# A 16-head windowed attention stage: query tiles projected in group order, two groups' scores and maxima placed beside the last query units, values in banks of their own

### Which function is being tuned?

```python
qkv = h @ w_qkv                                    # 16 query heads, 2 key/value heads, head size 64
q = rms_norm(q, q_gain); k = rms_norm(k, k_gain)
scores = einsum("bcqkgd,bcskd->bckgqs", q, k_band) * (HEAD_DIM ** -0.5)   # own chunk of 64 + 1 before
scores = where(valid, scores - slope * dist, NEG_INF)
m = maximum(max(scores, axis=-1), sink)
p = exp(scores - m)
denom = sum(p, axis=-1) + exp(sink - m)
o = einsum("bckgqs,bcskd->bcqkgd", p / denom, v_band)
x = x + o.reshape(bsz, s, 1024) @ w_o
x = x + square(relu(rms_norm(x, g) @ w_up)) @ w_down      # next stage
```

### Which lines change?

Queries are projected in the order of the groups (units 0, 1, 4, 5, 2, 3, 6, 7) and evicted straight into their tile; both gains and the factor 1/8 go into keys and norms. Norms of queries are made for two groups at a time, from one bank. The scores of the first group stand in TensorE's program after query unit j = 6, those of the second after j = 8, those of the third behind the last unit; the first two groups' maxima and the first group's exponentials stand within the query loops of VectorE and ScalarE. Each group has its own output bank and its own split, and a unit of the output projection waits for its group alone. Scores use banks 5 and 6 in turn. The copies of the residual by token move from VectorE to ScalarE.

```diff
-WO_EARLY = 4
 GROUP_ORDER = (0, 2, 1, 3)
+Q_ORDER = [2 * g + j for g in GROUP_ORDER for j in (0, 1)]
+S_BANKS = (5, 6)
+T_BANKS = ((2, 3), (4, 7), (5, 6), (1, 7))
+O_BANK = (1, 0, 4, 0)
...
-                    t.wait_ge(v_tok, 1)
-                nc.tensor.matmul(PS[:, (7, 5)[i // 4], 2 * i:2 * i + 2], QS[i % 2][:, :], blk[:, 0:P:RH], start=True, stop=True)\
+                    t.wait_ge(rq_rt, 1)
+                p = Q_ORDER[i]
+                nc.tensor.matmul(PS[:, 7, 2 * p:2 * p + 2], QS[i % 2][:, :], blk[:, 0:P:RH], start=True, stop=True)\
                     .then_inc(q_ss, 1)
 
             first_units_product(t, 2, u0, a0, h_operand(0, L), L, (n_lo, KD * NORM["qkv"]))
@@ -1731,44 +1734,50 @@
...
-                if j == 2:
+                if j == 3:
                     t.wait_ge(n_ri, 2 * NORM["qkv"] + 2)
                     nc.tensor.matmul(PS[:, 6, L:L + 1], RIN[:, RH:L], ident[:, 0:1], start=True, stop=True)
                     t.wait_ge(k_sq, 1)
                     nc.tensor.matmul(PS[:, 6, 0:L], blk, QKS[:, :], start=True, stop=True).then_inc(k_ss, 1)
-                elif j == 3:
+                elif j == 4:
                     t.wait_ge(v_ok, 1)
                     nc.tensor.transpose(PS[:, 5, 0:P], VF[:, 0:P], ident)
                     nc.tensor.transpose(PS[0:RH, 5, P:2 * P], VF[:, P:L], ident).then_inc(v_tr, 1)
-                if j >= 4:
-                    token_sums(j - 4)
-                if j in (5, 8):
-                    x_by_token_pe(t, j // 8)
-            token_sums(6)
-            token_sums(7)
+                if 3 <= j <= 7:
+                    token_sums(j - 3)
+                if j == 6:
+                    x_by_token_pe(t, 0)
+                    scores_pe(t, 0)
+                elif j == 8:
+                    x_by_token_pe(t, 1)
+                    scores_pe(t, 1)
+            for i in range(5, 8):
+                token_sums(i)
+            scores_pe(t, 2)
...
-                nc.scalar.activation(QS[i % 2][:, :], QR[i % 3][:, :], ACT.Square).then_inc(q_sq, 1)
-                nc.scalar.activation(Q[:, i], QR[i % 3][:, :], ACT.Copy, scale=VT[:, V_QS:V_QS + 1]).then_inc(q_gained, 1)
+                nc.scalar.activation(QS[i % 2][:, :], Q[:, Q_ORDER[i]], ACT.Square).then_inc(q_sq, 1)
 
             def query_roots(b):
 
-                act.wait_ge(rq_sc, b + 1)
-                heads = slice(8 * b, 8 * b + 8)
-                nc.scalar.activation(RQ[:, heads], RQ[:, heads], ACT.Sqrt, bias=VT[:, V_EPS:V_EPS + 1], scale=1.0 / RH)\
+                act.wait_ge(q_ss, 4 * b + 4)
+                act.wait_ge(q_eps, 2)
+                nc.scalar.activation(by_batch(RQ[:, :], b), by_batch(PS[:, 7, 0:NQ], b), ACT.Sqrt, bias=RT[:, 0:1])\
                     .then_inc(rq_rt, 1)
...
+                if j == 7:
+                    query_roots(0)
+                if j < 9:
+                    sp.upto(ahead(u))
                 copy_lo(act, u, a, n, TMP[a % 2][:, 0:n])
...
-                    nc.scalar.copy(RT[:, :], PS[:, 6, L:L + 1]).then_inc(rt_act, 1)
                 elif j == 5:
                     act.wait_ge(v_tr, 1)
                     nc.scalar.copy(VTOK[:, 0], PS[:, 5, 0:P])
                     nc.scalar.copy(VTOK[0:RH, 1], PS[0:RH, 5, P:2 * P]).then_inc(v_tok, 1)
-                if j >= 3:
-                    queries(j - 3)
-            queries(7)
-            query_roots(0)
+                elif j == 7:
+                    x_by_token_act(act, 0)
+                if j >= 2:
+                    queries(j - 2)
+                if j == 8:
+                    exponentials_act(act, 0)
             query_roots(1)
+            x_by_token_act(act, 1)
...
+            def queries(j):
+                evict(j, Q[:, Q_ORDER[j - 2]], None)
+
+            for j in range(9):
+                if j == 7:
+                    query_norms_dve(dve, 0)
+                    softmax_dve(dve, 0)
+                elif j < 7:
+                    sp.upto(ahead(u0 + j))
                 if j == 0:
                     norm_inverse(dve, "qkv")
                     evict(0, QK[:, :], k_own)
                 elif j == 1:
                     evict(1, VF[:, :], v_ok)
                 else:
-                    if j >= 5:
-                        dve.wait_ge(q_gained, j - 4)
-                    evict(j, QR[(j - 2) % 3][:, :], None)
-                if j == 4:
+                    queries(j)
+                if j == 2:
+                    nc.vector.tensor_scalar(NSNK[:, :], VT[:, V_SNK:V_SNK + NQ], -1.0, None, ALU.mult).then_inc(q_eps, 1)
+                elif j == 4:
                     dve.wait_ge(k_rt, 1)
                     dve_ch.step(nc.vector.reciprocal(QKR[:, :], QKR[:, :]))
                     dve_ch.wait()
                     for kv in two:
                         rows = half_rows(kv)
-                        m = nc.vector.scalar_tensor_tensor(K2[rows, kv], QK[rows, :], VT[rows, V_KG:V_KG + 1],
+                        m = nc.vector.scalar_tensor_tensor(K2[rows, kv], QK[rows, :], VT[rows, V_QS:V_QS + 1],
                                                            QKR[rows, :], ALU.mult, ALU.mult)
                     m.then_inc(k_norm, 1)
-                elif j == 7:
-                    x_by_token_dve(dve, 0)
-            x_by_token_dve(dve, 1)
-            for b in two:
-                query_squares(b)
-            for b in two:
-                query_norms(b)
+                    dve_ch.step(nc.vector.reciprocal(RT[:, :], PS[:, 6, L:L + 1]))
+                    dve_ch.wait()
+                    nc.vector.tensor_scalar(RT[:, :], RT[:, :], RT[:, 0:1], EPS * RH, ALU.mult, ALU.mult).then_inc(q_eps, 1)
+
+            def last_query():
+                queries(9)
+                inverse_sums_dve(dve, 0)
+
+            softmax_dve(dve, 1, last_query)
...
-            biases(range(12))
+            biases(range(4 * GROUP_ORDER[0], 4 * GROUP_ORDER[0] + 4))
             pool.wait_ge(k_norm, 1)
             for kv in two:
                 here, there = half_rows(kv), half_rows(1 - kv)
                 pool.dma_start(K2[there, kv], K2[here, kv]).then_inc(k2_in, 16)
-            biases(range(12, NQ))
+            for g in GROUP_ORDER[1:]:
+                biases(range(4 * g, 4 * g + 4))
...
+        def scores_pe(t, i):
+
+            g = GROUP_ORDER[i]
+            if i == 0:
+                t.wait_ge(k2_in, 32)
+                t.wait_ge(k_norm, 1)
+                t.wait_ge(q_eps, 2)
+                t.wait_ge(v_tok, 1)
+            else:
+                t.wait_ge(sc_read, i)
+            t.wait_ge(evicted, ACC["qkv"] + 2 * i + 4)
+            for j in two:
+                for par in two:
+                    rows = half_rows(par)
+                    m = nc.tensor.matmul(PS[:, S_BANKS[par], WIN * j:WIN * j + WIN], Q[rows, 2 * g + j],
+                                         K2[rows, g // 2], start=True, stop=True)
+            m.then_inc(sc_pe, 1)
+
+        def out_of(i, par):
+            return PS[half_rows(par), O_BANK[i], 0:2 * P].rearrange("p (j m) -> p j m", m=P)
...
             probs_transposes(0)
+            values(0)
+            scores_pe(t, 3)
             probs_transposes(1)
-            values(0)
+            wo_unit_pe(t, 0)
+            wo_unit_pe(t, 1)
             values(1)
-            t.wait_ge(o_lo, 1)
-            wo_unit_pe(t, 0)
             probs_transposes(2)
-            wo_unit_pe(t, 1)
+            wo_unit_pe(t, 2)
+            wo_unit_pe(t, 3)
+            values(2)
             probs_transposes(3)
-            values(2)
-            wo_unit_pe(t, 2)
+            wo_unit_pe(t, 4)
             values(3)
-            wo_unit_pe(t, 3)
-            t.wait_ge(o_lo, 2)
-
-        def attn_bank(b):
-
-            return (PS[:, b, :].rearrange("p (a j m) -> p a j m", a=2, j=2),
-                    [M2[:, :, part, 0:OWN].rearrange("p (a b j) m -> p b a j m", a=2, b=2)[:, b] for part in two])
+            wo_unit_pe(t, 5)
+            wo_unit_pe(t, 6)
+            x2_transposes_pe(t, 0)
+            wo_unit_pe(t, 7)
...
+        def group_out(i):
+            g = GROUP_ORDER[i]
+            return (PS[:, O_BANK[i], 0:2 * P].rearrange("p (j m) -> p j m", m=P),
+                    [M2[:, 2 * g:2 * g + 2, part, 0:OWN] for part in two])
...
-            sp.upto(FIRST["wo"] + WO_EARLY - 1)
-            exponentials(0)
-            exponentials(1)
             probs_copies(0)
-            exponentials(2)
+            exponentials_act(act, 1)
+            attention_hi(0)
+            sp.upto(FIRST["wo"] + 3)
+            exponentials_act(act, 2)
             probs_copies(1)
-            attention_hi(0)
-            exponentials(3)
+            attention_hi(1)
+            exponentials_act(act, 3)
+            sp.upto(FIRST["wo"] + 4)
             probs_copies(2)
-            sp.upto(FIRST["wo"] + WO_EARLY)
+            attention_hi(2)
+            sp.upto(FIRST["wo"] + 5)
             probs_copies(3)
-            sp.upto(FIRST["wo"] + WO_EARLY + 1)
```

(156 more changed lines are left out.)

35 lines of the change are left out of this document (removed).

### What did one profiled run look like?

The page is one execution under the profiler, slowest core; times in us unless marked ns, Lnnn a source line. Parts: engine busy times, 40 slices in busy tenths (PEclk is TensorE's granted clock), DMA queues, the critical chain, the costliest instruction groups (busy, mean ns, idle before and its releaser), DMA issues.

```text
span 715.8 us, 23002 instructions; the slowest of 8 cores (704.9 to 715.8 us)
## 1 busy us (share of the span) xinstructions
PE 650.7 (91%) x9050; PEld 560.9 (78%) x9050; DVE 498.7 (70%) x814; ACT 403.3 (56%) x758; POOL 161.5 (23%) x187
## 2 busy tenths in 40 slices
PE   3979999999999989889978999999999848899998
PEld 3858867777778777777867999999999835688886
DVE  4682867676675766673355898886776882889996
ACT  5565545453445435340444687775555664788874
POOL 0220003253432123323131342210002711022100
PEclk9998999999999999999977999999999976999999
DMA  8721211121011120112163577777675971689991
GB/s 239 243 88 60 79 42 33 56 84 33 33 63 62 63 62 33 62 39 87 60 191 120 176 250 237 228 229 241 231 237 205 289 275 58 226 291 323 346 327 48
DMA packets 32521, 108.23 MB, mean 151 GB/s; under 512 B 3456, under 2 KB 5760, under 8 KB 32416
## 3 DMA queue, kind: packets, MB, share of 16 engines
q1 hardware_dynamic: 32352, 106.68, 45.7%
q0 software_dynamic: 64, 0.10, 0.0%
HBM read 106.14 MB, written 0.52 MB: 149 GB/s over the span
## 4 chain that ended last, share of the span: by engine, by line
PE 79%; DVE 10%; issue 5%; ACT 3%; DMA 2%; DVEq 0%; POOL 0%; SPq 0%; ACTq 0%; POOLq 0%
PE ps L432 15%; PE ps L2045 13%; PE ps L470 7%; PE ps L672 7%; PE ps L434 7%; PE ps L979 5%; PE ps L669 5%; PE ps L1042 2%; DVE w_lo L405 2%; PE ps L448 2%; PE ps L1015 1%; PE ps L1035 1%; PE ps L825 1%; PE ps L841 1%; PE ps L1020 1%
## 5 line engine op out<-in xcount | busy, mean ns | idle before, releaser
L405 DVE TENSOR_TENSOR w_lo<-w_raw,w_hi 128x1024 fp32r<-128x1024 f32 x172 | 215.1, 1262 | 54.2 <-ACT w_hi L400 50.7
L400 ACT CAST w_hi<-w_raw 128x1024 fp32r<-128x1024 f32 x172 | 180.2, 1050 | 70.2 <-PE ps L434 21.8
L432 PE MATMUL ps<-h,w_hi 128*128 128x384 f32 (+1 forms) x296 | 83.7, 360 | 0.0
L434 PE MATMUL ps<-h,w_lo 128*128 128x192 f32 (+1 forms) x296 | 72.9, 246 | 0.0
L432 PE MATMUL ps<-hidden,w_hi 128*128 128x384 f32 x256 | 72.9, 359 | 0.0
L434 PE MATMUL ps<-hidden,w_lo 128*128 128x192 f32 x256 | 64.1, 250 | 0.0
L672 PE MATMUL ps<-own_x,w_own 128*128 128x196 f32 x272 | 60.7, 350 | 3.0 <-issue 2.7
L470 PE MATMUL ps<-h_first_half,w_hi 128*128 128x512 f32 x144 | 48.3, 419 | 11.5 <-DVE h_first_half L510 10.9
L434 PEld LDWEIGHTS ps<-h,w_lo 128*128 128x128 f32 x296 | 57.6, 195 | 0.0
L432 PEld LDWEIGHTS ps<-h,w_hi 128*128 128x128 f32 x296 | 56.7, 191 | 0.1
L672 PEld LDWEIGHTS ps<-own_x,w_own 128*128 128x128 f32 x272 | 43.8, 191 | 7.7 <-issue 5.4
(11 more groups left out here) (305 smaller groups left out, 1393.1 us busy)
## 6 DMA issues: line engine op xcount, KB each, us to landing
w_raw<-weights SPq DMA_DIRECT2D x172, 512.0 KB, 5.0
w_own<-weights SPq DMA_DIRECT2D x17, 512.0 KB, 3.6
x_first_half<-xw SPq DMA_DIRECT2D x4, 512.0 KB, 8.9
x_second_half<-xw SPq DMA_DIRECT2D x4, 512.0 KB, 13.0
own_x<-xw SPq DMA_DIRECT2D x2, 392.0 KB, 4.2
residual<-xw SPq DMA_DIRECT2D x1, 768.0 KB, 9.7
constants<-consts SPq DMA_DIRECT2D x1, 672.0 KB, 12.6
lora_w<-lora SPq DMA_DIRECT2D x1, 512.0 KB, 11.4
```

Of the source, the lines that this page charges most:

```text
L400: nc.scalar.copy(WH[slot][:, :], WR[raw][:, :]).then_inc(w_hi, 1)
L405: nc.vector.tensor_tensor(WL[slot][:, :], WR[raw][:, :], WH[slot][:, :].bitcast(F32), ALU.subtract).then_inc(w_lo, 1)
L432: nc.tensor.matmul(pair, WH[slot][:, w], both(k), start=first and k == 0, stop=False, skip_group_check=True)
L434: m = nc.tensor.matmul(acc_hi(a, n), WL[slot][:, w], both(k)[:, 0], start=False, stop=last and k == KD - 1, skip_group_check=True)
```

### What were the times without the change?

| | us |
|---|---|
| median of 3 runs | 717.9 (716.92 to 718.85) |
| the profiled execution's own time | 717.32 |
| its span on the slowest core (core 6) | 715.8 |
| spans of the 8 cores | 704.9 to 715.8 |
| PE busy | 650.7 (91%) |
| DVE busy | 498.7 (70%) |
| ACT busy | 403.3 (56%) |
| POOL busy | 161.5 (23%) |

### What was expected?

It took the kernel as bound by the chain from the last query to the last split attention result; the projection, ending at 617.7 us before, ends 1 to 5 us earlier, so 717.9 less 3 gives 714.9 us, range 708.5 to 720.0.

### Did it help?

Slower: a run takes 1.6% more time than it did.

The change makes the kernel slower: 729.77 us median against 718.09 us, a ratio of 1.0161 (95% interval 1.0137 to 1.0185), 11.7 us. The range ended at 720.0. The profiled execution took 728.25 us, with a span of 726.4 us on its slowest core (core 1); the eight cores lie between 721.1 and 726.4.

What follows compares the result with a forecast made beforehand.

Steps and rivals of the forecast that it cites:

- the sum for the last low part of an attention result: Attention stage: ScalarE's work per group, plus two weight casts, puts the last low part at 608 to 611 us, against 610.4 before.
- ScalarE as the pace of the stage: Attention stage: ScalarE sets the pace, per group 1.9 us of exponentials, 1.2 of copies, 0.5 of split, plus two weight casts.
- Three output units behind the last low part instead of four, 1.4 to 1.6 us less: Output projection's tail: one unit fewer behind the last low part saves 1.4 to 1.6 us.
- The wait for the keys: First scores behind query unit j = 6: TensorE stands still some 5.8 us until the keys land at about 574 us.
- its other side: Query units j = 7 to 9: the stop halves their clock, 2 us each, ScalarE's chain slips, 720.5 us; slower overall had chance 0.20.
- the first exponentials in its program behind unit j = 8: ScalarE among the query units: it reaches the first exponentials only behind unit j = 8, with three table loads of 1.28 us each.
- The first maxima 3 us earlier: First group's softmax: its maxima are ready near 578 us, 3 us earlier than before.
- The next stage passes the shift on: Stage behind the output projection: bound by TensorE, it passes the projection's earlier end on, 717.9 less 3 us.

### Why was the prediction wrong?

It forecast 3 us less; the kernel took 11.7 us more, 729.8 against 718.1. The step that failed is the sum for the last low part of an attention result, the point from which the last output units run. It took ScalarE as the pace of the stage and put that low part at 608 to 611 us, that is +55 to +58 from the first query product, about where it was before. It started at +68.2 us, against +56.9 before. Of these 11.3 us, 4.7 arise ahead of the first output unit and the others between it and the low part. All spans here are medians over the eight cores, from one profiled execution of each kernel.

**The sum had no term for VectorE's weight splits, and their place is the main cause that the runs show: 4.4 of the 12.0 us in the traces.** From the first output unit's start to the last one's end the cores took 19.6 us before and 26.5 after. With one output bank and one split for each group, VectorE's program puts the low part of the next weights behind the low part of a group's result. So the units that TensorE could have run while a result went through ScalarE and VectorE were not ready: it waited 5.1 us in four places for weight splits, the longest 2.3 us, and ran 3.4 us behind that one at the lower clock. The prediction counted the splits as ScalarE's work and never asked where VectorE's half of them stood. With nothing changed but these splits put ahead of the low parts, the waits for weights went, the output units took 23.1 us, the end came 4.4 us earlier in the trace, and the ratio to the kernel before fell from 1.0161 (1.0137 to 1.0185) to 1.0098 (1.0073 to 1.0123). Of the 3.5 us that the stretch still is longer, 1.9 are waits for results, and the second group's values, which stood ahead of the first unit before, now lie within it; that part was read from traces alone.

**ScalarE was not the pace.** It stood idle for 4.8, 2.8 and 2.8 us in front of three of the four results' high parts, waiting for TensorE's values; ahead of the first of these TensorE had two output units to run. The pace was a round trip through four engines' programs.

**"Three output units behind the last low part instead of four, 1.4 to 1.6 us less" was wrong too.** From that low part's start to the last unit's end it took 8.0 us before and 8.1 after: the three units began with the wait of 2.3 us for a weight split and then ran at the lower clock. With the splits put ahead it took 7.2 us.

**The wait for the keys was foreseen, its price was not.** The step said: the first scores stand behind query unit j = 6, the keys land 6.2 to 6.6 us after the issue, TensorE stands still for 5.8 us with three units left, and these end some 6 us later and by the scores between them. It did stand still, for 3.7 us, as it was late itself. But the query products ended 14.5 us later (+36.1 for +21.6 from the first query product), mostly because the granted clock was 0.50 from about +9 to +33, where the query units ran at 1.00 before, save for 3.4 us. A query unit with its sums took 2.07 us at 1.00 in the kernel before and 3.84 at 0.50 in the changed one, and five units (j = 4 to 8) ran at 0.50. The prediction had the half clock only as its other side, at 2 us a unit, the right size, but for three units. The later products reached the output stage by way of ScalarE: it has the first exponentials in its program behind unit j = 8, as the prediction said, and so they began at +33.8, against +28.2 before. With the scores one unit later they began at +30.7.

**"The first maxima 3 us earlier" was wrong.** They ended at +28.5 before and +28.3 after (581.3 and 579.9 us, less 552.8 and 551.6). The softmax was pulled in front of units, not forward in time: the first scores began at +23.4 for +23.6 before. There was little to gain, as the keys had landed at +21.5 before; and the changed kernel issued their copy later, at +16.3 for +14.9, so they landed at +22.8. From the first scores to the first transposes it took 16.5 us, against 10.2. With the scores one unit later, and nothing else, the query products ended 5.7 us earlier, the first transposes 3.2 and the end 3.1 in the trace; in the time of the whole kernel this isn't clear of the noise, with a ratio of 1.0142 (1.0077 to 1.0207). The place of the scores and that of the splits are nearly separate causes: scores behind the last two units and splits first together gave 6.8 us in the trace (3.2 and 4.4 alone), and 1.0083 (1.0047 to 1.012).

**The next stage passes the shift on.** From the last output unit to the end it took 98.1 us before and 98.7 after; this step held.

**What wasn't a cause.** The new stop of 2.6 us in front of the first token sums looked like one, since the low clock began behind it. In the kernel before, with the small products in the same order, TensorE stopped 3.0 us at the same place, the clock fell to 0.50 and was back 3.4 to 6.9 us later, and the time was 719.9 us, ratio 1.0009 (0.9982 to 1.0035). In the changed kernel, with these sums one unit later, the stop moved on, the clock stayed at 1.00 until about +16, and the time stayed (1.0175, 0.0078 either way).

**What stays open.** With the scores behind the last two units and the splits first, 5.3 us of the 12.0 in the traces are left: 3.4 up to the first transposes, 3.3 in the output units, less 1.4 between them. Of the 3.4 us, 2.5 lie ahead of the first exponentials, which begin at +30.7 for +28.2 before, since ScalarE has query units ahead of them though the maxima are there at +28.1. TensorE waits 3.9 us for the last query's squares, which stand behind these exponentials, but the probabilities for the first transposes are ready only 0.7 us before those start, so that wait costs 0.7 us at most. In place of one table load of 1.28 us there are three. Taking the exponentials out from between the query units wasn't tried, nor the table loads, nor the two residual copies of 0.59 us on ScalarE by themselves. The Trainium skill, page "ScalarE: Activation LUTs", section "What ACT_TABLE_LOAD costs", says that every switch to another set costs a load of about 1283 ns and a drain of about 1380 ns. The trace agrees on the load, 1.28 us each, and shows no drain of that length: the load at 585.42 us follows right behind a square, and the exponential starts at 586.72.

### What carries over to other kernels?

Before work is pulled forward, find the latest input that it needs and when that lands: here the keys landed at +21.5 us in the kernel before, where the first scores began at +23.6, so no place in TensorE's program could bring the scores more than 2.1 us forward, and the move put a wait ahead of query units that needed no keys. When one hand-over is cut into several, each engine's program gets more places in which independent work (a weight split) can stand behind a dependent step; put the independent work first at every one of them. The Trainium skill, page "DMA: Bandwidth & Descriptors", section "Rules for kernel authors", says to issue a DMA early and wait on its semaphore late. The runs agree: with the first wait on the keys one query unit later the end came 3.1 us earlier in the trace.

### What did the runs show of the hardware that I had not expected?

After a stop of 2.6 us in the changed kernel the granted clock fell to 0.50 and stayed there for 24 to 27 us, though TensorE was busy without a break for 11 of them (560 to 571 us on core 1, at 0.52 on average). After a stop of 3.0 us at the same place in the kernel before, followed by nearly the same matmuls, it was back at 1.00 after 3.4 to 6.9 us at 0.50. All eight cores show this in each case. No run here shows what decides it. So the clock behind a stop isn't to be read off from the length of the stop.

A copy of the keys within the on-chip memory, issued from GpSimd, took 6.2 to 6.6 us to land on the slowest core of both kernels (5.9 to 7.3 us over all cores), with the DMA engines' share at about 1.0 by the weights' loads.
